# Expert activations fetched as 512-byte rows and selected by VectorE, with three merge gates loaded before the last attention scores

## The edit

- Each row of `gelu_rows` is now 128 floats: for every expert three rows, tokens 0 to 127, 128 to 255, and the last 128 of the 288. They overlap, so each staged buffer is stored by two DMAs (1 KB and 512 bytes for each expert) where one of 1152 bytes stood.
- An indirect DMA fetches a whole row of 512 bytes for each of 128 tokens. Four of them fill one of two buffers; VectorE multiplies the four by an identity (or, for the samples, a mask of 32 columns), sums over the row, and goes on as before. As many indirect DMAs are issued as before. GpSimd now issues them in fours, two groups ahead, and waits until VectorE has used a buffer.
- The new buffers take the place of four of the eight Gelu buffers of the dense pass and of one of the two buffers through which the finished blocks are turned; the turn of block 0 stands one chunk earlier.
- Three of the six gate slots move to unused space, and their loads are issued before the wait for the last sequence's scores.

```diff
@@ -217,7 +217,7 @@
     RO = sb("RO", [P, 3, T])
     epsc = sb("epsc", [P, 3])
-    pcol = sb("pcol", [P, 3])
+    pcol = sb("pcol", [P, 2])
     rs8 = sb("rs8", [P, 2, HB])
@@ -252,7 +252,9 @@
            hflat[:, DC * TD:DC * TD + DM], hflat[:, DC * TD + DM:DC * TD + 2 * DM]]
     SG = [AR[:, C_ROW + 4 * TG * i:C_ROW + 4 * TG * (i + 1)].rearrange("p (i t) -> p i t", t=TG) for i in range(2)]
-    GB = [AR[:, C_OH + TD * i:C_OH + TD * (i + 1)] for i in range(8)]
+    GB = [AR[:, C_OH + TD * i:C_OH + TD * (i + 1)] for i in range(4)]
+    mask4 = AR[:, C_DOT + TG + TSA:C_DOT + TG + 2 * TSA]
+    EB = [AR[:, C_OH + 1024 + 512 * i:C_OH + 1024 + 512 * (i + 1)].rearrange("p (k t) -> p k t", k=4) for i in range(2)]
     EIX = {0: hflat[:, DC * T - 2 * P:DC * T - P], 1: hflat[:, DC * T - P:DC * T], 4: AR[:, C_DOT + TG:C_DOT + TG + TSA]}
@@ -261,15 +263,15 @@
     pick9 = RO[:, 1, 440:449]
     GST = [SQ[2][:, 0:HT], SQ[2][:, HT:T]]
-    GIN = [ZALL[:, 20 + b, :] for b in range(6)]
+    GIN = [SQ[0], SQ[1], SQ[3]] + [ZALL[:, 20 + b, :] for b in range(3, 6)]
     HST = [wide(2 * b, 1024).rearrange("p (a n) -> p a n", a=2) for b in range(2)]
     GST2 = [KBETA[:, 2 * b:2 * b + 2, 0:512] for b in range(2)]
     state = lambda st, q: st[:, q // 4, (q % 4) * P:(q % 4 + 1) * P]
-    gelus = nc.dram_tensor("gelu_rows", [NK * NK * TG, 1], F32, kind="Internal").ap()
-    gstore = gelus.rearrange("(k i j t) o -> k j i (t o)", i=4, j=NK, t=TG)
+    gelus = nc.dram_tensor("gelu_rows", [NK * NK * 3, P], F32, kind="Internal").ap()
+    gstore = gelus.rearrange("(k i j b) t -> k j i (b t)", i=4, j=NK, b=3)
     HTK = {0: PS[:, 0:2, :], 1: PS[:, 4:6, :], 4: PS[:, 6:8, :]}
     htk = lambda blk: HTK[blk].rearrange("p a b -> p (a b)")
-    YT = {0: AR[:, C_OH:C_OH + DM], 1: AR[:, C_OH + DM:C_OH + 2 * DM], 4: AR[:, C_OH:C_OH + DM]}
+    YT = AR[:, C_OH:C_OH + DM]
     DIJ = {2: AR[:, C_TK + 1792:C_TK + 1792 + 2 * P], 3: AR[:, C_TK + 2048:C_TK + 2048 + 2 * P]}
@@ -355,9 +357,10 @@
     vn_ld = Sig("v_rows_laid", 16 * NK)
     sg_s = Sig("gelu_rows_staged", 32)
-    ag_st = [Sig(f"gelu_rows_stored{b}", 16 * 16) for b in range(2)]
-    el_ld = [Sig(f"picked_gelu_loaded{c}", 16 * TSA) for c in range(NROW // TSA)]
-    a_v = Sig("expert_act_ready", NK, 8)
+    ag_st = [Sig(f"gelu_rows_stored{b}", 16 * 32) for b in range(2)]
+    el_ld = [Sig(f"picked_gelu_loaded{c}", 16 * NROW // 2) for c in range(2)]
+    el_us = Sig("picked_gelu_used", NROW // 4)
+    a_v = Sig("expert_act_ready", NK, 4)
     rr_mm, rr_s = Sig("routes_t_mm", 2), Sig("routes_t_ready", 2)
@@ -446,8 +449,6 @@
                     r = sp.value_load(PTAB[0:1, q * NPG + pg:q * NPG + pg + 1], min_val=0, max_val=a["ck"].shape[1] - 1)
                     sp.dma_start(k_pages(q)[:, :, pg * PAGE:(pg + 1) * PAGE], a["ck"][l, r]).then_inc(kc_ld[q % 2].sem, 16)
-            sp.wait_ge(qs_mm.sem, qs_mm.at(l, NSEQ))
-            sp.nop(nofuse=True)
             for b in range(2):
@@ -458,7 +459,11 @@
                 sp.dma_start(GIN[n % 6], gate_rows[n]).then_inc(gi_ld[n % 6].sem, 16)
-            for n in range(6):
+            for n in range(3):
+                gate_load(n)
+            sp.wait_ge(qs_mm.sem, qs_mm.at(l, NSEQ))
+            sp.nop(nofuse=True)
+            for n in range(3, 6):
                 gate_load(n)
@@ -568,31 +573,36 @@
                 for b in range(2):
                     g.wait_ge(sg_s.sem, sg_s.at(l, k * 2 + (b + 1)))
-                    g.dma_start(gstore[k * 2 + b], SG[b]).then_inc(ag_st[b].sem, 16)
+                    g.dma_start(gstore[k * 2 + b][:, :, 0:2 * P], SG[b][:, :, 0:2 * P]).then_inc(ag_st[b].sem, 16)
+                    g.dma_start(gstore[k * 2 + b][:, :, 2 * P:3 * P], SG[b][:, :, TG - P:TG]).then_inc(ag_st[b].sem, 16)
             for b in range(2):
-                g.wait_ge(ag_st[b].sem, ag_st[b].at(l, 16 * 16))
+                g.wait_ge(ag_st[b].sem, ag_st[b].at(l, 16 * 32))
                 g.nop(nofuse=True)
...
             g.nop(nofuse=True)
-            def picked_gelu(n):
-                blk, k = gathered(n)
-                g.indirect_dma_start(DOT[:, GCOL[blk] + k:GCOL[blk] + k + 1], None, gelus,
-                                     bass.IndirectOffsetOnAxis(ap=EIX[blk][:, k:k + 1].bitcast(U32), axis=0)).then_inc(el_ld[n // TSA].sem, 16)
-
-            for n in range(2 * TSA):
-                picked_gelu(n)
+            def picked_gelus(lot):
+                if lot >= 2:
+                    g.wait_ge(el_us.sem, el_us.at(l, lot - 1))
+                    g.nop(nofuse=True)
+                for j in range(4):
+                    blk, k = gathered(4 * lot + j)
+                    g.indirect_dma_start(EB[lot % 2][:, j, :], None, gelus,
+                                         bass.IndirectOffsetOnAxis(ap=EIX[blk][:, k:k + 1].bitcast(U32), axis=0)).then_inc(el_ld[lot % 2].sem, 16)
+
+            picked_gelus(0)
+            picked_gelus(1)
             g.wait_ge(vn_ld.sem, vn_ld.at(l, 16 * NK))
             g.nop(nofuse=True)
             for n in range(NROW):
-                if n + 2 * TSA < NROW:
-                    picked_gelu(n + 2 * TSA)
                 blk, k = gathered(n)
...
                 g.indirect_dma_start(ROW[n % 4], None, vrows,
                                      bass.IndirectOffsetOnAxis(ap=IDX[:, GCOL[blk] + k:GCOL[blk] + k + 1], axis=0)).then_inc(row_ld[n % 4].sem, 16)
+                if n % 4 == 3 and n // 4 + 2 < NROW // 4:
+                    picked_gelus(n // 4 + 2)
         g.wait_ge(y_v.sem, y_v.at(L - 1, 1))
@@ -1244,7 +1254,7 @@
                 pe.nop(nofuse=True)
                 for c in range(DC):
-                    src = YT[blk][:, c * P:(c + 1) * P]
+                    src = YT[:, c * P:(c + 1) * P]
                     if blk < NT:
@@ -1255,8 +1265,8 @@
                 for b in range(2):
                     out_chunk(d, b)
+            turned(0, 0)
             out_chunk(3, 0)
-            turned(0, 0)
             turned(1, 1)
@@ -1279,13 +1289,10 @@
         v.drain()
         cp(W[1][:, 0:1].bitcast(U32), pcol[:, 0:1])
-        ts(pcol[:, 1:2], pcol[:, 0:1], float(P), None, ALU.add)
         v.drain()
         ts(W[1][:, 0:1].bitcast(U32), W[1][:, 0:1].bitcast(U32), TSA - 1, None, ALU.bitwise_and)
         v.drain()
-        cp(pcol[:, 2:3], W[1][:, 0:1].bitcast(U32))
-        v.drain()
-        ts(pcol[:, 2:3], pcol[:, 2:3], float(2 * P), None, ALU.add)
+        cp(pcol[:, 1:2], W[1][:, 0:1].bitcast(U32))
         v.drain()
@@ -1817,12 +1824,18 @@
                     blk, k = gathered(n)
                     buf, act_ = ROW[n % 4], DOT[:, GCOL[blk] + k:GCOL[blk] + k + 1]
-                    if n % TSA == 0:
-                        cols = slice(GCOL[blk] + k, GCOL[blk] + k + TSA)
-                        v.wait_ge(el_ld[n // TSA].sem, el_ld[n // TSA].at(l, 16 * TSA))
+                    if n % 4 == 0:
+                        cols, b = slice(GCOL[blk] + k, GCOL[blk] + k + 4), n // 4 % 2
+                        x0, own = (0, ident[:, :]) if blk < NT else (P - TSA, mask4)
+                        v.wait_ge(el_ld[b].sem, el_ld[b].at(l, 64 * (n // 8 + 1)))
                         v.nop(nofuse=True)
+                        picks = EB[b][:, :, x0:P]
+                        tt(picks, picks, bc(own.unsqueeze(1), [P, 4, P - x0]), ALU.mult)
+                        v.drain()
+                        NV.tensor_reduce(DOT[:, cols], picks, AX.X, ALU.add)
+                        v.drain()
                         tt(DOT[:, cols], DOT[:, cols], GW[:, cols], ALU.mult)
-                        v.drain()
+                        v.drain().then_inc(el_us.sem, 1)
                     v.wait_ge(row_ld[n % 4].sem, row_ld[n % 4].at(l, 16 * (n // 4 + 1)))
@@ -1921,10 +1934,13 @@
             v.wait_ge(ring_used[RING - 1], tiles_used(l, G_W + G_U - 1))
             v.nop(nofuse=True)
+            v.wait_ge(oh_mm.sem, oh_mm.at(l, 64))
+            v.nop(nofuse=True)
+            ts(mask4, iota[:, 0:TSA], pcol[:, 1:2], None, ALU.is_equal)
             for n, blk in enumerate((0, 1, 4)):
                 cp(EIX[blk], IDX[:, GCOL[blk]:GCOL[blk] + (P if blk < NT else TSA)])
                 v.drain()
-                ts(EIX[blk].bitcast(U32), EIX[blk], float(TG), pcol[:, n:n + 1], ALU.mult, ALU.add)
+                ts(EIX[blk].bitcast(U32), EIX[blk], 3.0, float(n), ALU.mult, ALU.add)
             v.drain().then_inc(ex_r.sem, 1)
@@ -1939,7 +1955,7 @@
                 v.wait_ge(gl_s.sem, gl_s.at(l, NK + i_ + 1))
                 v.nop(nofuse=True)
-                tt(WB[:, i_, :], WB[:, i_, :], GB[i_ % 8], ALU.mult).then_inc(a_v.sem, 1)
+                tt(WB[:, i_, :], WB[:, i_, :], GB[i_ % 4], ALU.mult).then_inc(a_v.sem, 1)
                 if i_ >= 24:
@@ -2183,7 +2199,7 @@
             def staged(k, b, j):
                 if j == 0:
-                    s_.wait_ge(ag_st[b].sem, ag_st[b].at(l, k * 16))
+                    s_.wait_ge(ag_st[b].sem, ag_st[b].at(l, k * 32))
```

(9 more changed lines are left out.)

## The program it belongs to

```python
merged = jax.nn.sigmoid(gate_a) * y_a + jax.nn.sigmoid(gate_b) * y_b + jax.nn.sigmoid(gate_c) * y_c
return merged @ p["w_out"][l], ...
...
q = (xb @ w_q).reshape(blk, PEER_HEADS, 2, PEER_QDIM // 2)
s = jnp.einsum("thpd,pnd->thpn", q, keys).astype(jnp.float32)
...                                   # top 16 of 128 x 128 key pairs: eidx, best
g = jax.nn.softmax(best, axis=-1)
act = jax.nn.gelu(jnp.einsum("thkd,td->thk", u_tab[eidx], xb).astype(jnp.float32))
return jnp.einsum("thk,thkd->td", (g * act).astype(xb.dtype), v_tab[eidx])
```

## Where the time went without the edit

| | |
|---|---|
| median of 3 runs | 5774.37 us (5764.24 to 5776.36) |
| the profiled execution: its time / its span | 5776.74 us / 5775.2 us |
| mean granted TensorE clock | 0.97 |
| busy: PE / PEld / DVE / ACT / POOL | 95% / 79% / 41% / 14% / 23% of the span |
| chain that ended last, by engine | PE 88%, issue 3%, DVE 2%, DMA 2% |
| HBM traffic | 1097.92 MB read, 201.82 MB written |

### Its profile

One profiled execution on the slowest core, in us unless ns is written; L12 is line 12 of the kernel. 1 busy time (PEld: TensorE's weight loads), 2 busy tenths in 40 slices (PEclk: granted clock), 3 DMA queues, 4 the chain that ended last, 5 costly groups with the idle time before them and its releaser, 6 DMA issues.

```text
span 5775.2 us, 85586 instructions
## 1 busy us (share of the span) xinstructions
PE 5492.3 (95%) x29100; PEld 4538.5 (79%) x29100; DVE 2349.8 (41%) x5296; ACT 818.9 (14%) x1578; POOL 1322.7 (23%) x1553
## 2 busy tenths in 40 slices
PE   7999898799999999999989998978999999999998
PEld 5877776578778888888878777756787888888887
DVE  1423324231953345545314233242229432455443
ACT  1112112111123211000011121121011232110000
POOL 0000003200000176765200000031000002777642
PEclk9999998799999999999999999988999999999999
DMA  8871233722544479999788612346225444899996
GB/s 266 244 215 60 89 121 109 234 93 66 172 164 142 144 278 342 343 350 350 283 268 245 199 60 90 124 129 215 79 76 174 161 140 146 300 341 344 346 350 248
DMA packets 642565, 1169.29 MB, mean 202 GB/s; under 512 B 61072, under 2 KB 402064, under 8 KB 641248
## 3 DMA queue, kind: packets, MB, share of 16 engines
q1 hardware_dynamic: 510080, 760.84, 40.0%
q0 software_dynamic: 132192, 404.89, 19.6%
HBM read 1097.92 MB, written 201.82 MB: 225 GB/s over the span
## 4 chain that ended last, share of the span: by engine, by line
PE 88%; issue 3%; DVE 2%; DMA 2%; SPq 1%; POOLq 1%; DVEq 1%; POOL 1%; ACT 0%; ACTq 0%
PE PS L1207 33%; PE PS L1240 15%; PE PS L615 10%; PE PS L719 8%; PE PS L1153 3%; PE PS L846 2%; PE PS L1177 2%; PE PS L1226 2%; PE PS L1172 2%; PE PS L758 1%; DMA arena<-in_ck 1%; SPq L448 1%; POOLq L550 1%; PE PS L638 1%; PE PS L650 1%
## 5 line engine op out<-in xcount | busy, mean ns | idle before, releaser
L1207 PE MATMUL PS<-hT,ring 128*128 128x288 f32 (+1 forms) x8192 | 1902.8, 393 | 5.0 <-ACT arena L1986 5.0
L1207 PEld LDWEIGHTS PS<-hT,ring 128*128 128x128 f32 x8192 | 1548.5, 190 | 313.7 <-issue 5.4
L1240 PE MATMUL PS<-arena,ring 128*128 128x256 f32 x4096 | 884.9, 379 | 3.3 <-DVE arena L1942 3.3
L1240 PEld LDWEIGHTS PS<-arena,ring 128*128 128x128 f32 x4096 | 777.9, 190 | 109.7 <-issue 4.1
L1986 ACT ACTIVATE arena<-PS 128x272 f32<-128x272 f32 (+10 forms) x578 | 325.4, 573 | 2266.4 <-DVEq L1974 661.0
L719 PE MATMUL PS<-hT,ring 128*128 128x272 f32 x2304 | 604.5, 409 | 0.0
L580 POOL DMA_INDIRECT arena<-gelu_rows,hT x512 | 493.7, 964 | 164.7 <-issue 140.0
L719 PEld LDWEIGHTS PS<-hT,ring 128*128 128x128 f32 x2304 | 439.0, 198 | 93.1 <-issue 10.0
L615 PE MATMUL PS<-hT,ring 128*128 128x272 f32 x2048 | 478.1, 393 | 0.0
L1833 DVE SCALAR_TENSOR_TENSOR PS<-arena,PS 128x1024 f32<-128x1024 f32 x282 | 363.1, 1288 | 230.7 <-DMA arena<-v_rows,RO 221.5
L615 PEld LDWEIGHTS PS<-hT,ring 128*128 128x128 f32 x2048 | 385.4, 190 | 77.6 <-issue 0.9
(11 more groups left out here) (385 smaller groups left out, 4877.6 us busy)
## 6 DMA issues: line engine op xcount, KB each, us to landing
ring<-in_uv SPq DMA_DIRECT2D x768, 512.0 KB, 5.5
ring<-in_wst SPq DMA_DIRECT2D x312, 512.0 KB, 3.9
v_rows<-in_uv SPq DMA_DIRECT2D x256, 512.0 KB, 6.5
gelu_rows<-arena POOLq DMA_DIRECT2D x64, 576.0 KB, 4.1
arena<-in_ck SPq DMA_DIRECT2D x128, 256.0 KB, 5.1
arena<-in_cvv POOLq DMA_DIRECT2D x64, 256.0 KB, 4.0
hT<-in_cvv POOLq DMA_DIRECT2D x64, 256.0 KB, 5.5
gate_tiles<-arena SPq DMA_DIRECT2D x96, 136.0 KB, 2.7
```

Of the source, the lines that this page charges most:

```text
L1207: i = mm(PS[:, 2 + s % 2, 0:n], ring[:, s, c, :], src[:, c, :], start=(c == 0), stop=(c == DC - 1))
L1240: i = mm(PS[:, 2 + b, 0:TD], ring[:, s, j, :], WB[:, row, :], start=(row == 0), stop=(row == NK - 1))
```

## Timing with the edit

Run time stayed within half a per cent, up by 0.25%.

| | before | after |
|---|---|---|
| median | 5775.56 us (29 runs, 5764.24 to 5784.73) | 5789.17 us (28 runs, 5777.1 to 5801.8) |
| profiled execution: time / span | 5776.74 / 5775.2 us | 5777.0 / 5775.4 us |
| busy DVE / POOL | 41% / 23% | 44% / 24% |
| HBM read / written | 1097.92 / 201.82 MB | 1135.38 / 214.41 MB |

The ratio is 1.0025, 95% interval 1.0019 to 1.0032. By the medians the kernel became slower by 13.6 us; the ratio is taken over all runs and can differ a little from the quotient of two medians. Single executions of one kernel lie 20 to 25 us apart, and the profiled one of after happens to be shorter than all its timed runs. So the two spans can't be set against each other; the lengths of single stages can.

The account below looks back on a forecast made before the run. The prediction took TensorE to bound the passes, so the change could only do harm there. Selection 0, up to 1 us a layer at the boundary and 0 to 2 for gates summed to 0 to 6 us, about 3: 5777 us, between 5764 and 5798.

Parts of the forecast that it names:

- the likeliest case: Whole kernel: 5777 us, within 0.2% of the kernel before; chance 0.65.
- the prediction's sum: Whole kernel: all costs of the change together make it 0 to 6 us slower, about 3.
- slower: Whole kernel: the outcome of a kernel slower by more than 0.2%; chance 0.25.
- TensorE is the bound, so nothing can be gained.: Dense and third pass: TensorE is busy 100 of 100 us at full clock, so faster fetches cannot shorten them.
- The selection costs about 1.5 us a group, 108 us a layer, and none of it is on the path.: VectorE: 72 multiplications and sums a layer fit into its 40 to 50% free time and its waits; 0 on the path.
- A lag of 1 to 3 us, which the four remaining Gelu buffers take; up to 1 us a layer at the boundary.: Dense pass and pass boundary: fetches in fours with half the Gelu buffers delay VectorE; up to 1 us a layer may show.
- About 25 GB/s more may land later, but the rows have slack.: Row fetches: 64 KB in place of 0.5 KB adds about 25 GB/s to 352 at DMA share 0.97, absorbed by slack.
- The early gates gain nothing and cost 0 to 2 us a layer.: Before the merge: gates were already issued over 20 us early; 0.8 MB now competes with attention's pages, 0 to 2 us a layer.
- The other side: rows late, TensorE waits at the boundary and before the last chunk, about 5800 us.: Strongest way to clearly slower: full DMA engines bring rows below one per 2.76 us; 10 to 15 us a layer.

## Afterwards

### Why the prediction was right and wrong

The measured 5789.17 us lies in the stated range (5764 to 5798), but the likeliest case, 5777 us and no change, did not happen: the kernel became slower by 13.6 us (ratio 1.0025, 1.0019 to 1.0032). That is more than twice the top of the prediction's sum, 0 to 6 us. That the measured time fell into the range is luck: the range was drawn wider than the sum, and the sum was wrong; "slower" had been given a chance of 0.25.

**The main cause.** VectorE's selection and the new order of fetches together leave VectorE behind TensorE, and TensorE waits for it at the two places where it must: before the third pass, for the last Gelu multiplication, behind a row that VectorE does first; and after the seventh chunk, for the signal that block 1 is finished, which VectorE gives only when it has done all rows due by then (270 of 288) and added up the chunk. Behind the longer pauses TensorE's clock falls to half for a few microseconds. Neither part costs anything clear of the noise by itself. With the selection left out and the order kept, the kernel was 2.7 us above the one before (ratio 1.0006, 0.9997 to 1.0015). With work of the selection's size added to the kernel before, it was 1.4 us above (1.0001, 0.9992 to 1.001). With both, it was 14 us above. With both, but no row between the last three Gelu multiplications and four rows fewer due before the seventh chunk's sum, it was 5.2 us above (1.0012, 1.0003 to 1.0021), and the pause before the third pass was back at 1.64 to 1.67 us.

How far VectorE is behind can be read from how often it had to wait for ScalarE's Gelu in the dense pass of layer 1 (2000 to 2440 us, 128 tiles; an engine that waits is not behind). The lines are of before, without the selection, with the work added to before, and after:

```profile
DVE arena L1942 <- ACT arena L2216: 185.4, 104, 3.1
```

```profile
DVE arena L1953 <- ACT arena L2227: 148.4, 80, 3.1
```

```profile
DVE arena L1946 <- ACT arena L2220: 138.6, 77, 3.1
```

```profile
DVE arena L1958 <- ACT arena L2232: 75.8, 29, 3.1
```

104, 80, 77, and then 29 times. What ties the two together can be read from the code and the timeline, but was not tested by itself: GpSimd may fetch the next four values only when a selection has freed their buffer, and issues the next rows only behind those four, so that the rows come in bursts of four and any lag of VectorE is handed on to them. In the timeline of after the values go out back to back, and VectorE, its selection done at 2387.01 us, waits 2.80 us for a row:

```profile
2386.85 0.16 DVE L1837 TENSOR_TENSOR arena<-arena,RO 128x4 f32<-128x4 f32 x1
2387.21 0.94 POOL L602 DMA_INDIRECT hT<-v_rows,RO  x1 [0.30 <-DVEq L1838]
2388.45 0.95 POOL L590 DMA_INDIRECT arena<-gelu_rows,hT  x1 [0.31 <-issue]
2389.71 0.95 POOL L590 DMA_INDIRECT arena<-gelu_rows,hT  x1 [0.30 <-issue]
2389.81 1.29 DVE L1846 SCALAR_TENSOR_TENSOR PS<-arena,PS 128x1024 f32<-128x1024 f32 x1 [2.80 <-DMA arena<-v_rows,RO]
...
2390.96 0.94 POOL L590 DMA_INDIRECT arena<-gelu_rows,hT  x1 [0.30 <-issue]
```

**The size.** The first two passes over the experts are the same everywhere: from the start of their first product to that of their last, 998.0 or 998.1 us in each layer of all eight profiles. What differs inside the passes comes behind these two. All the terms can be seen in one execution, that of the changed kernel with its gate loads put back. Pauses before the third pass: 3.22 + 2.84 against 2 x 1.64, 2.8 us. First 1536 products of the third pass, six of its eight chunks, in part at the lowered clock: 334.82 and 333.30 against 331.78 us, 3.0 + 1.5. The turn (transposition) of block 0's finished sum, no longer inside a pause: 2 x 0.87, 1.7. The late row before the seventh chunk's sum of layer 2: pause 3.78 against 1.84, transposes 1.94 against 1.06, last chunk 57.45 against 55.42, 4.9 us. Together 13.9 us. In the changed kernel's own profiled execution the row was in time and the same terms give 1.1 + 3.4 + 1.7 = 6.2 us; how late VectorE comes differs from one execution to the next.

The spans alone would not give these sums. The first execution spans 14.1 us more than before, but it began the passes of layer 1 5.2 us later, took 2.6 us less between the passes of the two layers and 2.4 us less at the end; that this comes to nothing is luck. The second has the same span as before, since the rest of it ran 6.0 us faster. The stages outside the passes differ by some microseconds between executions of any of the kernels (the first pass began between 1426.5 and 1440.9 us). So the terms and their sizes are shown, 6 to 14 us in two executions; that they average to the 13.6 us between the medians is likely, but not shown.

**Step by step.**

- *TensorE is the bound, so nothing can be gained.* Right: it is busy for 100 of 100 us inside the passes in both kernels.
- *The selection costs about 1.5 us a group, 108 us a layer, and none of it is on the path.* The size was near: 1.68 us a group, and VectorE's busy time grew by 192.6 us, 96 a layer. Taken alone the step also held, as the kernel before with that work added shows. It failed in combination: free time of 40 to 50% says nothing about where the remaining waits lie, and the new order of fetches had already turned the rests at the chunk ends into waits for rows (11.8 us of rest left with the selection out, 69.1 before, from 2400 to 2900 us).
- *A lag of 1 to 3 us, which the four remaining Gelu buffers take; up to 1 us a layer at the boundary.* This is the step that failed. The buffers protect the pass (TensorE never stopped in it), but its last multiplication has nothing behind it: there every lag is a pause. The pause grew by 0.4 to 1.6 us a layer, near the 1 us that was allowed for, but the term left out the clock, which fell behind the pause and added 1.5 to 3.0 us: 2.0 to 4.6 us a layer in place of up to 1.
- *About 25 GB/s more may land later, but the rows have slack.* The reads grew by 37.5 MB, about 24 GB/s over the time of the fetches (an estimate with 288 rows a layer at the schedule's 2.76 us). The bytes did no harm: fetches of 4 or 512 bytes gave 5779.43 and 5779.46 us. The Trainium skill, "DMA: Bandwidth & Descriptors", section Specifications, states that below 512 bytes a transfer is done as a read-modify-write and misses the line rate. The traces fit this only loosely: the fetches of 512 bytes moved 367 in place of 345 GB/s at a DMA share of 0.99 in place of 0.95, and no run shows how a transfer of 4 bytes is done. TensorE did not wait for either. The slack of the rows, on the other hand, was gone: 54.1 us of rest at the chunk ends became 0.9 us.
- *The early gates gain nothing and cost 0 to 2 us a layer.* Right on the gain; a cost is not seen. On the kernel before they gave a ratio of 1.0001 (0.9991 to 1.0012), and put back in the changed kernel they left the loss at 1.0025.
- *The other side: rows late, TensorE waits at the boundary and before the last chunk, about 5800 us.* The two places were the right ones. The reason given, full DMA engines, was wrong: without the selection the same bytes at a share of 0.98 to 0.99 cost 2.7 us in all. The size was 7 us a layer in place of 10 to 15.
- The turn of block 0 one chunk earlier was not priced. It costs 0.9 us a layer, because before it was hidden in a pause that TensorE has anyway. With the clock undisturbed the third pass takes 445.7 us with it and 444.8 without, from the start of the first product to that of the last.

What stays open: of the 5 to 7 us left after moving the rows, 1.7 are the turn of block 0; the late end of layer 1 (4.4 us) was seen in one execution, and how often it happens was not measured. Returning the Gelu buffers from four to eight was not tried by itself. The traces speak against them as the cause: where the pause was longest, 3.22 us, ScalarE's last Gelu still came directly behind TensorE's last product, and the kernel without the selection has the same four buffers and a pause of 1.64 to 1.67 us.

### What to carry to other kernels

In this kernel free time of an engine, averaged over a stage, did not protect the places where the critical engine had to wait for it. Look at the last item before each hand-over, and keep other work away from it. Two uses of the same slack can each be free and cost together, so price them together. Before moving a short piece of work off a hand-over, see whether it was hidden in the wait; and when a pause of TensorE grows between two dense stretches, read the granted clock behind it as well as the pause.

### What was unexpected of the hardware

A pause of 1.64 us between two stretches in which TensorE was always busy left the granted clock at 1.00. With pauses of 1.99, 2.40, 2.84 and 3.22 us in the same place it fell to its lower level, 1.2 GHz, in each case (0.58, 0.57, 0.60 and 0.50 on average over the 4 us behind), and the first 1536 products took 1.5 to 3.0 us longer. So a pause 0.35 us longer cost 2.0 us in all (layer 2 of after: pause 1.99 us, products 333.47 us in place of 331.78). A pause of 1.84 us after the seventh chunk left the last chunk at 55.42 us, one of 3.78 us made it 57.45. The length of the pause does not tell all: after the eighth chunk of layer 1 of before the pause is 1.84 us too, short transposes of 32 columns follow, and the clock read 0.65 from 2877 to 2881 us and 0.50 from 2881 to 2885 us. The Trainium skill, "TensorE: Matmul & The Clock Gate", section "What's actually happening", describes a gate with the two levels 1.2 and 2.4 GHz, set by how busy the engine has lately been. The trace agrees on both levels (0.50 and 1.00) and on the fall after idleness.
